# Softmax attentions: TensorE's small products of a step in two groups instead of four, outputs one step later

## What was changed

The order of TensorE's instructions in `softmax_pair` changes, and with it the tables of shares. Before, a step was: scores of this step, guests, transposition of head 0 of the last step, guests, transposition of head 1, guests, outputs of the last step, guests. Now a step is: outputs of the step before the last, scores of this step, transposition of head 0 of the last step, guests, transposition of head 1, guests. A sixth step holds only the last outputs. The transposed values of a pair, which stood between the guests of step 0 and the scores of step 1, stay there. The rotary product of F stands ahead of the transposition of head 1 in place of that of head 0. No product is added or taken away, and the guests of each step add up to as many as before.

```diff
-                for qt in range(TT + 1):
-                    share = iter(shares[qt])
-
-                    def dense():
-                        nonlocal at
-                        n = next(share, 0)
-                        for i in range(at, at + n):
-                            guest(i)
-                        at += n
-
+
+                def dense(n):
+                    nonlocal at
+                    for i in range(at, at + n):
+                        guest(i)
+                    at += n
+
+                for qt in range(TT + 2):
+                    if qt == 1 and values is not None:
+                        pe.wait_ge(S("soft_ofree", 1), pair + 1)
+                        transpose_values("soft", pair, po, src)
+                    if qt > 1:
+                        outputs(qt - 2)
                     if qt < TT:
                         pe.wait_ge(S("soft_exp", 2), unit0 + (2 * qt + 2))
                         scores_of(qt)
-                    dense()
-                    if qt == 0 and values is not None:
-                        pe.wait_ge(S("soft_ofree", 1), pair + 1)
-                        transpose_values("soft", pair, po, src)
+                    if 0 < qt <= TT:
+                        transposes(2 * qt - 2)
+                    if qt <= TT:
+                        dense(shares[qt][0])
                     if rope:
                         rope(qt)
-                    if qt:
-                        transposes(2 * qt - 2)
-                        dense()
+                    if 0 < qt <= TT:
                         transposes(2 * qt - 1)
-                        dense()
-                        outputs(qt - 1)
-                        dense()
+                        dense(shares[qt][1])
...
-            SHARES8 = ((6,), (1, 2, 2, 2), (1, 2, 2, 2), (1, 2, 2, 1), (2, 2, 2))
-            SHARES6 = ((6,), (1, 1, 2, 1), (1, 1, 1, 1), (1, 1, 1, 1), (1, 2, 2))
+            SHARES8 = ((6,), (3, 4), (3, 4), (3, 3), (3, 3))
+            SHARES6 = ((6,), (2, 3), (2, 2), (2, 2), (2, 3))
```

## The computation

```python
# A: chunked_relpos_attention
s = einsum('bqhd,bkhd->bhqk', q_blk, k_band) * scale + bias
p = softmax(where(valid, s, -inf)); out = einsum('bhqk,bkhd->bqhd', p, v_band)
# C: mla_attention
s = (einsum('bqhd,bkhd->bhqk', qn, k_nope) + einsum('bqhr,bkr->bhqk', qr, k_rope)) * scale
p = softmax(where(mask, s, -inf)); out = einsum('bhqk,bkhd->bqhd', p, v)
# F: forgetting_attention
logits = einsum('bhqd,bhkd->bhqk', qb, k) * scale + cq[..., :, None] - cum[..., None, :]
probs = softmax(where(kpos <= qpos, logits, -inf)); out = einsum('bhqk,bhkd->bhqd', probs, v)
# around them: projections, merges and feed-forwards, all of the form  activations @ weights
```

## Where the time went without the edit

| | |
|---|---|
| median of 3 runs | 2430.76 us (2428.9 to 2430.9) |
| profiled execution, time / span | 2429.54 us / 2427.4 us |
| TensorE matmul busy | 2366.6 us (97%) |
| VectorE / ScalarE / GpSimd busy | 1111.1 (46%) / 882.7 (36%) / 1185.8 (49%) us |
| mean granted TensorE clock | 0.993 |
| outputs matmuls L363, busy share by slice of the span | slices 2 to 4, 8 to 9, 19 to 20, 31 to 33 of 40 |

### Its profile

The page is one execution under the profiler, slowest core; times in us unless marked ns, Lnnn a source line. Parts: engine busy times, 40 slices in busy tenths (PEclk is TensorE's granted clock), DMA queues, the critical chain, the costliest instruction groups (busy, mean ns, idle before and its releaser), DMA issues.

```text
span 2427.4 us, 36100 instructions
## 1 busy us (share of the span) xinstructions
PE 2366.6 (97%) x11542; PEld 1864.5 (77%) x11542; DVE 1111.1 (46%) x1851; ACT 882.7 (36%) x1377; POOL 1185.8 (49%) x1572
## 2 busy tenths in 40 slices
PE   7999899999999999999999999999999999999997
PEld 5776677667888888877778888887877678888885
DVE  4366655433323223536664434254446655242444
ACT  3354444444322223424423222245334243222254
POOL 5344553225564554543325555566533245555564
PEclk9999999999999999999999999999999999999998
DMA  4221112114332232332213323323321223323232
GB/s 155 88 87 48 40 52 61 49 53 125 109 104 88 94 109 81 98 99 64 90 45 104 106 88 101 95 84 105 105 71 62 87 69 96 113 85 105 85 93 92
DMA packets 62826, 211.47 MB, mean 87 GB/s; under 512 B 7008, under 2 KB 7392, under 8 KB 62736
## 3 DMA queue, kind: packets, MB, share of 16 engines
q1 hardware_dynamic: 56160, 194.27, 25.5%
q10 hardware_dynamic: 6576, 15.97, 2.0%
HBM read 208.06 MB, written 2.16 MB: 87 GB/s over the span
## 4 chain that ended last, share of the span: by engine, by line
PE 39%; issue 30%; POOL 25%; DVE 2%; DVEq 1%; ACT 1%; POOLq 1%; DMA 1%; ACTq 0%; SPq 0%
POOL w_lo L1796 25%; PE acc L269 11%; PE acc L271 11%; PE acc L270 11%; PE sc L415 1%; PE po L363 1%; PE po L529 1%; PE pt L345 1%; PE sc L529 1%; PE sc L642 0%; DVE cums L1398 0%; DMA raw<-in_w_in 0%; DVE x L1769 0%; PE acc L623 0%; POOLq L1825 0%
## 5 line engine op out<-in xcount | busy, mean ns | idle before, releaser
L1796 POOL TENSOR_TENSOR w_lo<-raw,w_hi 128x256 fp32r<-128x256 f32 x1506 | 1142.5, 791 | 1169.1 <-ACT w_hi L734 1167.0
L269 PE MATMUL acc<-act_hi,w_hi 128*128 128x512 f32 x1768 | 716.8, 405 | 20.3 <-DVE act_lo L1209 15.5
L271 PE MATMUL acc<-act_hi,w_lo 128*128 128x512 f32 x1768 | 692.0, 391 | 0.0
L270 PE MATMUL acc<-act_lo,w_hi 128*128 128x512 f32 x1768 | 691.7, 391 | 0.0
L734 ACT CAST w_hi<-raw 128x1024 fp32r<-128x1024 f32 (+1 forms) x390 | 392.1, 1016 | 379.5 <-PE acc L271 193.8
L269 PE MATMUL acc<-y_hi,w_hi 128*128 128x512 f32 x1108 | 446.3, 403 | 1.0 <-POOL w_lo L1796 1.0
L271 PE MATMUL acc<-y_hi,w_lo 128*128 128x512 f32 x1108 | 432.1, 390 | 0.0
L270 PE MATMUL acc<-y_lo,w_hi 128*128 128x512 f32 x1108 | 431.6, 390 | 0.0
L269 PEld LDWEIGHTS acc<-act_hi,w_hi 128*128 128x128 f32 x1768 | 333.5, 189 | 110.2 <-issue 33.8
L271 PEld LDWEIGHTS acc<-act_hi,w_lo 128*128 128x128 f32 x1768 | 333.4, 189 | 71.4
L270 PEld LDWEIGHTS acc<-act_lo,w_hi 128*128 128x128 f32 x1768 | 334.4, 189 | 65.7 <-issue 2.9
(11 more groups left out here) (313 smaller groups left out, 2112.4 us busy)
## 6 DMA issues: line engine op xcount, KB each, us to landing
raw<-in_w_ffn_wide SPq DMA_DIRECT2D x120, 512.0 KB, 3.5
raw<-in_w_in SPq DMA_DIRECT2D x104, 512.0 KB, 3.5
raw<-in_w_rest SPq DMA_DIRECT2D x72, 512.0 KB, 3.5
raw<-in_w_gate SPq DMA_DIRECT2D x24, 512.0 KB, 3.6
raw<-in_w_ple_gate SPq DMA_DIRECT2D x16, 512.0 KB, 3.5
raw<-in_w_branch SPq DMA_DIRECT2D x24, 256.0 KB, 2.6
raw<-in_w_ffn_narrow SPq DMA_DIRECT2D x16, 384.0 KB, 3.0
x<-in_x ACTq DMA_DIRECT2D x16, 256.0 KB, 3.5
```

Of the source, the lines that this page charges most:

```text
L269: nc.tensor.matmul(dst, w[0], src[0], start=start, stop=False)
L270: nc.tensor.matmul(dst, w[0], src[1], start=False, stop=False)
L271: return nc.tensor.matmul(dst, w[1], src[0], start=False, stop=stop)
L1796: last = nc.gpsimd.tensor_tensor(w_lo[:, slot, cut], raw[:, slot % 2, cut], w_hi[:, slot, cut], ALU.subtract)
```

## Timing with the edit

The kernel needs nearly the same time, 0.28% less.

| | before | after |
|---|---|---|
| median, 13 runs each | 2432.20 us (2428.9 to 2433.4) | 2424.44 us (2422.5 to 2427.1) |
| ratio of the times | | 0.9972 (95% interval 0.9963 to 0.9980) |
| profiled execution, span | 2427.4 us | 2420.5 us |
| TensorE / VectorE / ScalarE / GpSimd busy | 2366.6 / 1111.1 / 882.7 / 1185.8 us | 2359.4 / 1110.9 / 885.1 / 1186.9 us |
| mean granted TensorE clock | 0.993 | 0.993 |

The kernel became 6.8 us faster by the ratio (4.9 to 9.0 us by its interval); the two medians lie 7.8 us apart. The other engines do what they did before, and the clock is the same.

What follows compares the result with a forecast made beforehand. The prediction took TensorE to bound the softmax stages, its products unchanged; 3.2 us from borders in A and C plus 1.6 us from C's waits made 4.8 us, giving 2426.0 us, range 2421.0 to 2430.5.

Steps and rivals of the forecast that it cites:

- Outputs next to scores: Pairs of A and C, steps 2 and 3: both borders fall away, 0.2 us each time, 3.2 us over eight pairs.
- The wait in C: Head 1's transposition in C, now behind two pieces: 0.13 us gained in three steps of four pairs, 1.6 us.
- Moving transpositions gains nothing by itself: Softmax stages: transpositions pay no border between small and dense products, so moving them alone gains nothing.
- F at nothing: Pairs of F: no gain counted, since its scores use more rows and the cost comes back at their border.
- The other side: Outputs, scores, transposition group: unready inputs cost 0.15 us in 64 steps, 9.6 us, kernel 2435.6 us; chance of slower 0.08.

## Looking back

### Why the prediction was right, and where it fell short

The change made the kernel 0.28% faster (0.20% to 0.37%), 6.8 us by the ratio. The forecast was faster by 4.8 us, to 2426.0 us; measured were 2424.44 us. The direction and the main mechanism were right; one step was wrong, and one term was put at nothing that is small but there.

In what follows a pair is one call of `softmax_pair` (two heads; four calls in attention A, four in C, eight in F), a step one pass of its loop, and a dense piece three products of 512 columns, which start 0.23 us apart.

**The main cause of the outcome** is the cost of borders in TensorE's stream between products on the whole array and products on half of its rows (scores of A and C, 64 rows) or columns (outputs, 64 columns). In the trace TensorE starts a dense product's weight load 0.23 us ahead of its matmul; across such a border the load starts together with its own matmul, and the product starts, or lets the next one start, 0.1 us later than between dense products. That the late load is the reason of the 0.1 us is not shown: between outputs and scores the load is late too, and no such 0.1 us is there. The change puts half-array products next to each other, so there are fewer borders. With F's scores cut from 66 to 64 rows, so that they too use half of the rows, what the change gives a pair of F rose from 0.16 to 0.70 us (35.81 to 35.11 us a pair): for the rows the border by shape is shown. For the outputs' columns it is read from the timelines and from the run in which only the outputs moved.

- **Outputs next to scores, forecast 0.2 us twice in each pair of A and C, 3.2 us: right.** With the outputs moved alone a pair of A went from 31.94 to 31.54 us and one of C from 31.20 to 30.75 us, 4 x 0.40 + 4 x 0.45 = 3.4 us in the eight pairs.
- **The wait in C, forecast 1.6 us: right.** Head 1's transposition waits until ScalarE has copied head 0's result, and one dense piece does not cover that. Before the change, the starts around it came 0.45 us later in a pair than where nothing waits (0.01, 0.10 and 0.20 us ahead of the transposition in three steps, and 0.14 us in all behind its start), 1.8 us in the four pairs. After the change they are gone. With one piece put back there in all four steps, a pair of C took 30.86 us in place of 30.18; half of that lies in the last step, where the kernel before had two pieces.
- **"Moving transpositions gains nothing by itself": wrong, the step that failed.** With head 0's transposition moved alone, and nothing in A waiting, a pair of A still went from 31.94 to 31.76 us. A transposition between dense products pays no border, as forecast. But one that moves directly behind half-array scores takes over the border that a dense product had there, and it pays 0.06 us, where the dense product paid 0.11 us. It happens in three steps, and once more behind outputs in the last step, where both moves are needed (0.11 becomes 0.06 us). That explains 0.2 of the 0.27 us that a pair of A gave beyond the forecast, and in C, where the scores end with a mask product on the whole array and the move gives 0.03 us a step, 0.14 of the 0.22 us.
- **F at nothing, since the cost would come back at its scores of 66 rows: nearly right, the term was too small.** The reason given held: with the outputs moved alone, their 0.11 us border fell away and F's scores of 384 columns took 1.11 us to the next start in place of 1.00. But each pair still gave 0.16 us, 1.3 us in all. 0.05 us of it is the transposition behind the outputs in the last step; the other 0.1 us lies in differences of about 0.01 us over many starts, and its cause stays open.
- **The other side, new waits of 0.15 us in each of 64 steps: did not come.** In the pairs of A and F TensorE idles 0.02 us at most after the change. In C its only waits for scores are three of 0.9 us, for the second exponential of a pair's step 0, and they stood there before and after. They are 2.7 us in all, which the change does not touch.

By pairs the sum is 4 x 0.67 + 4 x 1.02 + 8 x 0.16 = 8.0 us. The forecast's terms by pair of A, C and F were 0.4, 0.8 and 0 us; they came out 0.67, 1.02 and 0.16 us.

On the loads, the Trainium skill, "TensorE: Matmul & The Clock Gate", Part 2, "Step-by-step: what each phase is for", says that a weight load is pulled ahead of running matmuls when its row groups do not conflict or when it goes to the background buffer. The trace agrees for whole-array products (the load starts 0.23 us ahead) and for scores of 66 rows, and for half-array ones behind whole-array ones it shows no load ahead (0.01 us or nothing); which of the two conditions fails there, no run shows. The Trainium skill, on the same page, Part 3, "The mechanism", says that loads overlap running matmuls only when the row groups differ. Here the measurement decides against that: dense products, all on the same rows, load 0.23 us ahead throughout.

### What to carry to other kernels

In a stream of dense products like this one, small products that use half of the array's rows or columns cost about 0.1 us at each border to whole-array ones; put them next to each other, and let a small whole-array product stand at the border rather than a large one. Products on the whole array, transpositions among them, can stand alone between dense ones without a border (a 128x128 block costs 0.11 us, alone or in a group of four), as long as the dense stretch ahead covers the copy or normalisation that they wait for. Measure such a reordering by the period of one stage in the trace: steps of 0.2 us a pair are clear there, while the total of the run with the transposition moved alone could not be told from no change (ratio 0.9981 to 1.0001).

### What the runs showed of the hardware that was not expected

A matmul that contracts over fewer rows can be slower. With F's scores over 64 rows in place of 66 a pair took 35.81 us in place of 34.41, and the kernel 2441.32 us in place of 2429.97. Around a group of scores of 384 columns, from the start of the last dense product ahead to the start of the second one behind, it is 2.13 us with 64 rows and 1.76 us with 66. The border explains only part of it: the four matmuls themselves take 1.48 us to the next start with 64 rows. The two heads stood on the same rows in this run. In A, where the heads stand on different halves of the rows, the same stretch with 64 rows takes 1.51 us (129.64 to 131.15 us in the kernel before). That suggests that it is the shared half that costs; no run changed that alone.
